# Filler tiles in another order: thirteen gate tiles beside the triangular solve

## The edit

The order of the filler units becomes: thirteen gates, all 24 convolution units, three gates. So tiles 0 to 12 are gates, tiles 13 to 36 in the chunks are convolutions, and 37 to 39 gates. The helper `gate_of` gives a tile's gate number, or none for a convolution. The solve's scratch moves from the gate buffers to `conv_y`; the counts by which VectorE places the tiles between the solve's steps go from 5500 to 5000 and from 2200 to 1250; TensorE's waits follow the new order.

```diff
--- before.py
+++ after.py
@@ -163,9 +163,11 @@
         UNITS = [(w_in, 3 * D, P), (w_in, 3 * D + P, P), (w_in, 3 * D + 2 * P, 3 * 32)]
         for j in range(PAIRS):
             UNITS += [(w_in, D + j * P, P), (w_in, j * P, P), (w_in, 2 * D + j * P, P)]
+        GATES_AHEAD = 13
+        UNITS += [(w_in, GATE0 + n * P, P) for n in range(GATES_AHEAD)]
         for j in range(PAIRS):
             UNITS += [(w_in, CONV0 + q * D + j * P, P) for q in (0, 2, 1)]
-        UNITS += [(w_in, GATE0 + n * P, P) for n in range(2 * KT)]
+        UNITS += [(w_in, GATE0 + n * P, P) for n in range(GATES_AHEAD, 2 * KT)]
         DENSE = len(UNITS)
         for matrix in (w_br_b, w_br_a, w_mix_out, wq_mem, wo_mem):
             UNITS += [(matrix, j * P, P) for j in range(KT)]
@@ -758,7 +760,6 @@
             conv_u = a.sb("conv_u", [P, T + 2])
             conv_y = a.sb("conv_y", [P, T])
             gate = a.sb("gate", [P, 2, T])
-            prod = gate[:, :, :]
             (clear, rows_in, turned, tt_in0, tt_in1, q_mm, q_ok, u_mm, u_ok, s_mm, s_added, s_ok, y_mm, y_ok) = map(
                 a.sem, ("clear", "rows_in", "turned", "tt_in0", "tt_in1", "q_mm", "q_ok", "u_mm", "u_ok", "s_mm", "s_added", "s_ok", "y_mm", "y_ok"))
             (m_in, solve_step, solved, t_out, cx_ok, cu_ok, c1_ok, c2_ok, c3_ok, yb_ok, yb_out, gate_ok) = map(
@@ -785,6 +786,9 @@
             DONE, BEFORE = 2, 13
             NF = DENSE - FILL
             CONVS = 3 * PAIRS
+
+            def gate_of(f):
+                return f if f < GATES_AHEAD else f - CONVS if f >= GATES_AHEAD + CONVS else None
             PAIRED = NF - BEFORE - NCH
 
             def fillers(c):
@@ -814,12 +818,13 @@
                         sp.dma_start(to[c % STAGES][:, :, :], scr[:, :, c, :].rearrange("j p e -> p j e")).then_inc(staged[c % STAGES], 16)
 
                 def store(f):
-                    if f < CONVS:
-                        if f % 3 == 2:
-                            sp.wait_ge(yb_ok, f // 3 + 1)
-                            sp.dma_start(yb_scr[:, f // 3, :], conv_y[:, :]).then_inc(yb_out, 16)
+                    n = gate_of(f)
+                    if n is None:
+                        j, q = divmod(f - GATES_AHEAD, 3)
+                        if q == 2:
+                            sp.wait_ge(yb_ok, j + 1)
+                            sp.dma_start(yb_scr[:, j, :], conv_y[:, :]).then_inc(yb_out, 16)
                     else:
-                        n = f - CONVS
                         sp.wait_ge(gate_ok, n + 1)
                         sp.dma_start(gates_scr[:, n, :], gate[:, n % 2, :]).then_inc(gate_out[n % 2], 16)
 
@@ -885,14 +890,14 @@
             @block.scalar
             def _(act):
                 def post(f):
-                    if f >= CONVS:
-                        n = f - CONVS
+                    n = gate_of(f)
+                    if n is not None:
                         act.wait_ge(used, made(f))
                         if n >= 2:
                             act.wait_ge(gate_out[n % 2], 16 * (n // 2))
                         nc.scalar.activation(gate[:, n % 2, :], filler_bank(f)[:, :], ACT.Sigmoid, bias=col("gate_b", n)).then_inc(gate_ok, 1)
                         return
-                    j, q = divmod(f, 3)
+                    j, q = divmod(f - GATES_AHEAD, 3)
                     if q == 0:
                         act.wait_ge(used, made(f))
                         if j >= 1:
@@ -943,9 +948,9 @@
             def _(dve):
 
                 def post(f):
-                    if f >= CONVS:
+                    if gate_of(f) is not None:
                         return
-                    j, q = divmod(f, 3)
+                    j, q = divmod(f - GATES_AHEAD, 3)
                     if q == 1:
                         dve.wait_ge(cx_ok, j + 1)
                         dve.wait_ge(used, made(f))
@@ -986,17 +991,17 @@
                     post(f)
                 step = Steps(dve, solve_step)
                 dve.wait_ge(m_in, 16)
-                STEP, TILE = 200, 5500
+                STEP, TILE = 200, 5000
                 posted, work = DONE, 0
                 for n in range(1, C - 1):
                     left, later = n, C - 1 - n
-                    pr = prod.rearrange("p a t -> p (a t)")[:, 0:2 * left * later].rearrange("p (h j t) -> p h j t", h=2, j=left)
+                    pr = conv_y[:, 0:2 * left * later].rearrange("p (h j t) -> p h j t", h=2, j=left)
                     step(nc.vector.tensor_tensor(pr, inv[:, :, 0:n, n:n + 1].to_broadcast([P, 2, left, later]),
                                                  inv[:, :, n:n + 1, n + 1:C].to_broadcast([P, 2, left, later]), ALU.mult))
                     step(nc.vector.tensor_tensor(inv[:, :, 0:n, n + 1:C], inv[:, :, 0:n, n + 1:C], pr, ALU.add))
                     work += 2 * (STEP + 2 * left * later)
                     if posted < BEFORE - 1 and work >= TILE * (posted - DONE):
-                        work += 2200
+                        work += 1250
                         post(posted)
                         ahead(posted)
                         posted += 1
@@ -1041,16 +1046,18 @@
 
                     if ks[0] == 0:
                         before = f - 2
-                        if before >= CONVS:
-                            pe.wait_ge(gate_ok, before - CONVS + 1)
+                        n = gate_of(before)
+                        if n is None:
+                            j, q = divmod(before - GATES_AHEAD, 3)
+                            pe.wait_ge((cx_ok, cu_ok, yb_ok)[q], j + 1)
                         elif before >= DONE:
-                            pe.wait_ge((cx_ok, cu_ok, yb_ok)[before % 3], before // 3 + 1)
+                            pe.wait_ge(gate_ok, n + 1)
                     unit(pe, FILL + f, filler_bank(f), ks)
 
                 for f in range(DONE, BEFORE):
                     filler(f, range(KT))
                 pe.wait_ge(clear, 1)
-                pe.wait_ge(yb_ok, 1)
+                pe.wait_ge(gate_ok, DONE)
                 for c in range(NCH):
                     x, y = c % 2, c % STAGES
                     first = fillers(c)[0]
```

## The program it belongs to

```python
p = xn @ w_in                                  # all columns in one projection
r, k, v, w, ... = p[..., :RW_COLS]             # recurrence
y = wkv7_scan(r, decay, k, v, -kk, kk * aa)    # one step per token
cx, cb, cc = split(conv_cols)                  # 3 x 1024 columns
y_b = cb * causal_dwconv(cc * cx, conv_w)      # three taps
g_a, g_b = split(sigmoid(gate_cols + gate_b))  # 2 x 1024 columns
merged = g_a * (y_a @ w_br_a) + g_b * (y_b @ w_br_b)
```

## Where the time went without the edit

| what | value |
|---|---|
| median of 3 runs | 1236.99 us (1236.53 to 1241.01) |
| the profiled execution, its own time | 1236.75 us |
| its span in the trace | 1234.8 us |
| mean granted TensorE clock | 0.978 |
| busy: TensorE, VectorE, ScalarE | 1154.1, 774.6, 606.5 us |
| the solve's steps on VectorE | 292.5 to 355.8 us |
| the first matmul of the recurrence starts | 357.5 us |

### Its profile

How to read it: one execution, slowest core, us unless ns; L and a number is a source line. 1 busy time by engine, 2 the same in 40 slices (tenths; PEclk the granted TensorE clock), 3 DMA queues, 4 the chain that set the end, 5 groups by cost and what they waited for, 6 DMA issues and landing times. The chain is left out here.

```text
span 1234.8 us, 19459 instructions
## 1 busy us (share of the span) xinstructions
PE 1154.1 (93%) x7916; PEld 918.1 (74%) x7916; DVE 774.6 (63%) x1178; ACT 606.5 (49%) x915; POOL 77.3 (6%) x135
## 2 busy tenths in 40 slices
PE   6999999999889999998999999889699999999983
PEld 6987777777667777775778878758587777888862
DVE  2136666665857765565765433333568899998877
ACT  4237667652113333334443332243547788888862
POOL 1000000000021111120000000000030000000012
PEclk9999999999989999999999999999899999999997
DMA  9573466567944555544735422300389999999965
GB/s 288 148 231 113 148 213 184 148 207 220 239 140 108 143 129 154 143 136 164 278 118 166 157 68 86 119 18 1 110 270 384 398 399 397 400 400 397 401 259 189
DMA packets 239900, 255.28 MB, mean 207 GB/s; under 512 B 52359, under 2 KB 178465, under 8 KB 237953
## 3 DMA queue, kind: packets, MB, share of 16 engines
q1 hardware_dynamic: 233044, 235.08, 57.4%
q0 software_dynamic: 5760, 14.17, 3.4%
q10 hardware_dynamic: 1005, 4.76, 1.6%
HBM read 212.52 MB, written 41.46 MB: 206 GB/s over the span
## 5 line engine op out<-in xcount | busy, mean ns | idle before, releaser
L240 PE MATMUL bank<-xn_hi,w_hi 128*128 128x512 f32 (+1 forms) x664 | 281.0, 423 | 5.5 <-DVE conv_y L964 4.9
L242 PE MATMUL bank<-xn_hi,w_lo 128*128 128x512 f32 (+1 forms) x664 | 262.0, 395 | 0.0
L241 PE MATMUL bank<-xn_lo,w_hi 128*128 128x512 f32 (+1 forms) x664 | 260.6, 392 | 0.0
L235 DVE TENSOR_TENSOR w_lo<-raw,w_hi 128x1024 fp32r<-128x1024 f32 x106 | 129.8, 1225 | 167.3 <-ACT w_hi L223 166.7
L223 ACT ACTIVATE w_hi<-raw 128x1024 fp32r<-128x1024 f32 x106 | 111.4, 1052 | 110.3 <-PE bank L242 100.4
L240 PEld LDWEIGHTS bank<-xn_hi,w_hi 128*128 128x128 f32 (+1 forms) x664 | 125.4, 189 | 42.5 <-issue 7.6
L241 PEld LDWEIGHTS bank<-xn_lo,w_hi 128*128 128x128 f32 (+1 forms) x664 | 125.5, 189 | 31.1 <-issue 6.9
L242 PEld LDWEIGHTS bank<-xn_hi,w_lo 128*128 128x128 f32 (+1 forms) x664 | 125.1, 188 | 28.7
L1162 DVE TENSOR_TENSOR xn_lo<-piece,xn_hi 128x1024 fp32r<-128x1024 f32 x76 | 88.8, 1219 | 4.9 <-ACT xn_hi L1157 4.9
L1157 ACT ACTIVATE xn_hi<-piece 128x1024 fp32r<-128x1024 f32 x76 | 77.1, 1066 | 20.0 <-DMA piece<-in_w_e_up 9.7
L1762 PE MATMUL bank<-xn_hi,x_hi 128*128 128x512 f32 x188 | 75.7, 402 | 6.6 <-DVE xn_lo L1162 6.6
(11 more groups left out here) (369 smaller groups left out, 1971.2 us busy)
## 6 DMA issues: line engine op xcount, KB each, us to landing
raw<-in_w_in SPq DMA_DIRECT2D x66, 512.0 KB, 4.0
piece<-in_w_e_up SPq DMA_DIRECT2D x11, 2048.0 KB, 20.6
piece<-in_w_e_gate SPq DMA_DIRECT2D x9, 2048.0 KB, 18.0
piece<-in_w_e_down SPq DMA_DIRECT2D x9, 2048.0 KB, 20.5
rkv<-in_w_e_gate SPq DMA_DIRECT2D x7, 2048.0 KB, 17.9
rkv<-in_w_e_down SPq DMA_DIRECT2D x7, 2048.0 KB, 20.5
rkv<-in_w_e_up SPq DMA_DIRECT2D x5, 2048.0 KB, 22.0
raw<-in_wkv_mem SPq DMA_DIRECT2D x16, 512.0 KB, 4.4
```

Of the source, the lines that this page charges most:

```text
L235: ops.tensor_tensor(w_lo[:, u % RING, :, 0:wide], raw[:, n % RAWS, :, 0:wide], w_hi[:, u % RING, :, 0:wide].bitcast(F32), ALU.subtract).th ...
L240: nc.tensor.matmul(out[0:wide, :], w_hi[:, n, k, 0:wide], hi[:, k, :], start=first, stop=False)
L241: nc.tensor.matmul(out[0:wide, :], w_hi[:, n, k, 0:wide], lo[:, k, :], start=False, stop=False)
L242: return nc.tensor.matmul(out[0:wide, :], w_lo[:, n, k, 0:wide], hi[:, k, :], start=False, stop=end)
```

## On the chip

New time over old: 1.0204, so slower.

The changed kernel takes 1264.0 us, median of four runs (1262.04 to 1264.28), against 1237.9 for the kernel before (four runs, 1236.53 to 1241.01): a ratio of 1.0204 with a 95% interval of 1.0181 to 1.0227. That is 26 us slower; the forecast was 1249 with a range that ended at 1257.

What follows compares the result with a forecast made beforehand. The prediction took the gate-store loop beside the solve as the bound: the first chunk's second multiply plus 13 us (plus 10 with shorter loops), the recurrence giving next to nothing back. It forecast 1249 us, range 1239 to 1257.

Steps and rivals of the forecast that it cites:

- main mechanism: Beside the solve: low part, store, gate, high part, next low part form a loop that paces every tile, against TensorE's 5.5 us.
- That the loop would run at every tile: Beside the solve: the loop, at one tile in three before, runs at every tile, 7.7 us or 9.7 behind chunk loads.
- The ten rounds from the low part of tile 2 to that of tile 12: Beside the solve: low parts for tiles 3 to 12 take 7 x 7.7 + 3 x 9.7 = 83 us, ending at 379.4.
- The loop's starting point: Beside the solve: the ten rounds are counted from a low part that ends at 296.4 us.
- the first chunk's second multiply: Behind the solve: starts at about 380 against 366.2, plus 13 us; with loops of 7.5 and 9 us, plus 10.
- That the recurrence gives next to nothing back, TensorE being full there and VectorE having room for the convolutions,: In the chunks: next to nothing won; TensorE has no idle time, VectorE, idle 27 of 70 us, has room.
- The gain that had been named: Beside the solve: VectorE sheds some 11 us of convolution work; if that were all, some 10 us would be won.

## Looking back

### Why the prediction was wrong in size, though its main mechanism held

**The main cause.** The kernel became 26 us slower above all because each of the gate tiles beside the solve went through a loop in which SyncE issued a tile's store only behind a weight load that waited for VectorE's low part of the next tile, while ScalarE could fill neither of its two gate buffers, nor make the next high part behind the gate, until that store had landed. By the two timelines 16.9 of the 27.6 us between the spans had arisen when the first chunk went on behind the solve; 7.6 arose in the two chunks that have one tile each, now a convolution (below). With the stores issued ahead of the loads, and nothing else changed, the kernel took 1236.13 us, 0.9962 of the kernel before instead of 1.0204; with four gate buffers and the old order it took 1236.97. TensorE's waits for gates fell from 19.0 us to 2.4 and 0.6. The Trainium skill, "DMA: Bandwidth & Descriptors", section "Anatomy of one DMA — SWDGE (gpsimd) path", says that any wait on a semaphore happens on the issuing sequencer before dispatch; the trace agrees for SyncE, whose store of 342.32 went out 0.41 us behind the load of 341.91 that the low part had held back.

**That the loop would run at every tile** and not only at one in three was right. The ten rounds from the low part of tile 2 to that of tile 12 were forecast as 83 us and took 84.2. The three with chunk loads ahead of the store took 9.39, 9.13 and 9.48 us, each a little under the forecast of 9.7; the other seven took 7.54 to 8.99, 8.0 on average, over the forecast of 7.7.

**The loop's starting point** was set 2 us too early: the first low part was to end at 296.4 and ended at 298.45. The value 296.4 is that of the kernel before (295.18 and 1.22), where ScalarE has nothing to do for tile 2, a convolution output. A gate there waits for TensorE to finish the tile: it started at 295.49 after 6.60 us idle, and the high part that had begun at 292.48 before began at 296.07. With this and the 1.2 us by which the forecast of the ten rounds fell short, the first chunk's second multiply (the matmul that takes VectorE's copy `qs` and the solved block, once in each chunk) started 16.9 us later than before, at 383.12 against 366.18. The forecast says 13 us there; by its own two starts, 380 and 366.2, it is 13.8.

**That the recurrence gives next to nothing back, TensorE being full there and VectorE having room for the convolutions,** is the step that failed and put the time out of the range: what the moved tiles do to the chunks was put at nothing and cost 7.6 us, in a loss of 26 where some 12 were forecast. That VectorE has room was judged by its busy time in the chunks that have two tiles, with a slip in the sum (70 less 39.08 us is 30.9 us idle, not 27; with the convolutions VectorE was busy 47.50 of the 70). For those chunks it held: from chunk 1 to chunk 11 both kernels take 148.7 us between second multiplies. But the thirteen convolution tiles moved into the chunks reach as far as chunks 11 and 12, which have one tile each, where only gates had been. In the first of them the convolution's product waits on VectorE behind the transposes, ScalarE's part waits for it, the split of the weights comes behind that, and the copy that the next chunk needs stands last in VectorE's order. It started at 558.90, and TensorE waited 3.18 us ahead of the multiply behind it. In the second the three instructions of the output stood there (569.01 to 571.3), and the wait was 2.42 us, while VectorE was busy only 9.67 of the 14 us from 559 to 573. The four steps from chunk 11 to chunk 15 took 49.6 us instead of 42.1. With the work of these two tiles put behind that copy on both engines they took 42.8, and the kernel 1258.33 us, 1.0143 of the kernel before: beside its 1237.9 us that would be some 1255.6 us (an estimate), inside the range. So the order on the engine decided it, and busy time couldn't show it.

**TensorE's clock** added to the loss, and the forecast had no term for it. Nine tiles beside the solve began after a wait for a gate. Four of them, those that start at 321.06, 330.19, 339.66 and 365.20, ran in part at the lower level; the others kept the upper one behind waits of 0.75 to 2.07 us. The timeline of the changed kernel shows one of the four:

```profile
330.19 0.50 PE L242 MATMUL bank<-xn_hi,w_hi 128*128 128x512 f32 x1 [2.02 <-ACT gate L898]
...
331.52 0.63 PE L243 MATMUL bank<-xn_lo,w_hi 128*128 128x512 f32 x1
331.95 0.63 PE L244 MATMUL bank<-xn_hi,w_lo 128*128 128x512 f32 x1
...
336.01 0.39 PE L242 MATMUL bank<-xn_hi,w_hi 128*128 128x512 f32 x1
336.24 0.39 PE L243 MATMUL bank<-xn_lo,w_hi 128*128 128x512 f32 x1
```

The tile starts at 330.19, after 2.02 us idle. From 331.52 to 331.95 the matmuls start 0.43 us apart, and from 336.01 to 336.24 they are 0.23 apart: the levels of 1.2 and 2.4 GHz. The granted clock of 330 to 350 was 0.83. The Trainium skill, "TensorE: Matmul & The Clock Gate", section "Wait — 56ns, not 53.3ns?", gives 426.7 ns for the lower level and 215.7 for the upper with 512 columns; the trace agrees with the first (0.43 us) and shows some 230 for the second here. Beside the solve it didn't set the pace, since all ten gates of tiles 3 to 12 were released by a store and none by a slow tile. Behind the first chunk's late multiply it did cost time: from 382 to 390 us the granted clock was 0.57, and the step to the next chunk's second multiply took 14.04 us instead of 12.81; in the three of the other kernels where the clock of the eight microseconds around and behind that multiply was 0.79, the step took 12.76 to 12.99, and in the fourth, at 0.59, it took 13.99. In the last chunks the lower level is part of the 7.6 us: the granted clock was 0.88 from 559 to 573 us and 0.84 from 573 to 584, and 1.00 in the same chunks once the work of the two tiles stood behind the copy (559 to 580). The waits ahead of the three multiplies of these chunks are 5.85 us there against 1.24 in the kernel before, so 4.6 of the 7.6 us are more waiting. That the other 3.0 are the clock is likely and not shown by a run of its own.

**The rest** is the 1.2 us between chunks 0 and 1, told above with the clock, and 1.9 us behind the last chunk. Together, 16.9, 1.2, 7.6 and 1.9 are the 27.6 us between the two spans. The stretch from chunk 15's second multiply to the end is 665.0 us before, 666.9 after, and 665.0 to 665.9 in the four other kernels, so about half of it lies within what such profiles differ by; what makes the other half wasn't looked into.

**The gain that had been named** (some 10 us, if VectorE's convolution work left the solve and nothing else happened) was there to be had. With the stores ahead of the loads and the two tiles behind the copy the kernel took 1229.75 us, 11 less than the kernel before on the same chip, and the second multiply of chunk 0 started at 357.59 instead of 366.18. TensorE's two waits of the kernel before, 5.4 us for the transposes and 4.9 for convolution outputs, are gone there, with 2.0 us for the solved blocks and 1.6 for gates in their place.

### What to carry to other kernels

Before work of one kind is put where another was, follow the whole circle of a buffer: who may fill it, which store frees it, and what that store stands behind in its issuing engine's order. A circle that ran at one tile in three, in a kernel where TensorE waited 4.9 us for such tiles in all, became the pace when it ran at every tile; issuing the store first, or two more buffers, cut it. And judge moved work by its place in an engine's order at the tightest stage it reaches: a low busy share did not show what now stands ahead of the copy that the next stage waits for.

### What the runs showed that had not been expected

With the gate stores issued ahead of the weight loads, the same 13 stores and the loads moved in less time: the DMA engines' share was 1.01 at 264 GB/s in 292 to 330 us (0.88 at 220 in the kernel before), and TensorE still kept its pace there, busy 36.74 of 38 us. What came late instead were the solved blocks: TensorE waited 3.0 us for them in that kernel and 4.1 in the one with four gate buffers. And cutting the loop in either of these two ways gave the same time, 0.9962 and 0.9966 of the kernel before, but not the whole gain: that took the order in the last chunks as well, and then it was 0.992.
